# A hybrid attention and recurrence layer on eight cores: full tiles in the gated sums, value weights by pairs of blocks, a longer late group of low passes, and new orders

**Profile.** How to read it: one execution, slowest core, us unless ns; L and a number is a source line. 1 busy time by engine, 2 the same in 40 slices (tenths; PEclk the granted TensorE clock), 3 DMA queues, 4 the chain that set the end, 5 groups by cost and what they waited for, 6 DMA issues and landing times.

```text
span 184.1 us, 2938 instructions; the slowest of 8 cores (180.7 to 184.1 us)
## 1 busy us (share of the span) xinstructions
PE 166.7 (91%) x1044; PEld 139.7 (76%) x1044; DVE 138.7 (75%) x245; ACT 101.9 (55%) x165; POOL 39.2 (21%) x37
## 2 busy tenths in 40 slices
PE   0399999999999999996899999999989999999950
PEld 0267787678999989896889989988657776888730
DVE  0399933278976899969999999889899996146661
ACT  4598912368317578725657626128529725957161
POOL 4000144534100000005710504041550000251041
PEclk9999999999999999999699999999999999999995
DMA  4999994079936337508503304469990553330002
GB/s 93 275 300 311 327 319 162 0 231 296 342 149 216 120 123 241 215 0 246 214 0 114 114 5 140 130 203 324 346 350 39 171 131 114 117 116 0 2 0 57
DMA packets 10414, 30.62 MB, mean 166 GB/s; under 512 B 1440, under 2 KB 1568, under 8 KB 10400
## 3 DMA queue, kind: packets, MB, share of 16 engines
q1 hardware_dynamic: 10192, 30.04, 50.3%
q10 hardware_dynamic: 208, 0.40, 0.9%
HBM read 29.90 MB, written 0.26 MB: 164 GB/s over the span
## 4 chain that ended last, share of the span: by engine, by line
PE 77%; DVE 9%; ACT 4%; issue 3%; DMA 3%; POOL 1%; SPq 0%; POOLq 0%; ACTq 0%; DVEq 0%
PE psum L1202 15%; PE psum L1205 14%; PE psum L1208 14%; PE psum L1372 8%; PE psum L1266 7%; PE psum L1280 7%; DMA w_raw<-w_first 3%; PE psum L1384 2%; PE psum L1359 2%; PE psum L1335 2%; DVE work L1042 2%; DVE k_raw L1120 2%; PE psum L1257 2%; PE psum L1198 1%; DVE w_lo L513 1%
## 5 line engine op out<-in xcount | busy, mean ns | idle before, releaser
L682 ACT ACTIVATE w_hi<-w_raw 128x1024 fp32r<-128x1024 f32 (+2 forms) x43 | 42.5, 1005 | 21.8 <-PE psum L1280 8.0
L513 DVE TENSOR_TENSOR w_lo<-w_raw,w_hi 128x1024 fp32r<-128x1024 f32 (+2 forms) x36 | 40.8, 1150 | 7.1 <-ACT w_hi L682 7.1
L1202 PE MATMUL psum<-hT_hi,w_hi 128*128 128x264 f32 (+1 forms) x136 | 41.0, 301 | 2.0 <-DVE f L930 2.0
L1208 PE MATMUL psum<-hT_hi,w_lo 128*128 128x264 f32 (+1 forms) x136 | 40.2, 296 | 0.0
L1205 PE MATMUL psum<-hT_lo,w_hi 128*128 128x264 f32 (+1 forms) x136 | 40.2, 296 | 0.0
L513 POOL TENSOR_TENSOR w_lo<-w_raw,w_hi 128x1024 fp32r<-128x1024 f32 x7 | 16.9, 2410 | 60.0 <-ACT w_hi L682 60.0
L1202 PEld LDWEIGHTS psum<-hT_hi,w_hi 128*128 128x128 f32 (+1 forms) x136 | 25.9, 191 | 3.6 <-DVE f L930 2.2
L1205 PEld LDWEIGHTS psum<-hT_lo,w_hi 128*128 128x128 f32 (+1 forms) x136 | 25.9, 191 | 1.1
L1208 PEld LDWEIGHTS psum<-hT_hi,w_lo 128*128 128x128 f32 (+1 forms) x136 | 26.0, 191 | 0.7
L1372 PE MATMUL psum<-aT,xk 128*128 128x256 f32 (+2 forms) x80 | 20.7, 396 | 0.1
L1202 PE MATMUL psum<-w_hi,hT_hi 128*128 128x512 f32 (+1 forms) x32 | 13.8, 430 | 7.7 <-ACT w_hi L682 7.7
(11 more groups left out here) (193 smaller groups left out, 275.7 us busy)
## 6 DMA issues: line engine op xcount, KB each, us to landing
w_raw<-w_chunks SPq DMA_DIRECT2D x42, 512.0 KB, 6.5
xk<-tokens_k SPq DMA_DIRECT2D x8, 320.0 KB, 7.7
xT<-tokens_t SPq DMA_DIRECT2D x8, 264.0 KB, 8.2
w_raw<-w_first SPq DMA_DIRECT2D x4, 256.0 KB, 6.3
w_raw<-w_ik SPq DMA_DIRECT2D x1, 288.0 KB, 12.2
consts<-t_consts SPq DMA_DIRECT2D x1, 278.5 KB, 12.2
kcos<-t_kcos SPq DMA_DIRECT2D x1, 264.0 KB, 13.9
ksin<-t_ksin SPq DMA_DIRECT2D x1, 264.0 KB, 14.6
```

The lines of the kernel that those rows point to most:

```text
L513: return eng.tensor_tensor(low_part(c), raw(c), high_part(c).bitcast(F32), ALU.subtract)
L682: act.activation(high_part(c), raw(c), ACT.Copy).then_inc(whi.sem, 1)
L1202: pe.matmul(dst, a_hi, m_hi, start=first, stop=False)
L1208: return pe.matmul(dst, a_lo, m_hi, start=False, stop=last)
```

**Timings so far.**

| what | before |
| --- | --- |
| median of 3 runs | 187.37 us (186.33 to 187.6) |
| the profiled execution: its time, its span | 186.14 us, 184.1 us |
| TensorE busy | 166.7 us (91%), 1044 matmuls |
| TensorE loading weights (beside it) | 139.7 us (76%) |
| VectorE busy | 138.7 us (75%) |
| ScalarE busy | 101.9 us (55%) |
| GpSimd busy | 39.2 us (21%) |
| chain that ended last | TensorE 77%, VectorE 9%, ScalarE 4% |
| TensorE's granted clock, mean of the span | 0.981 |
| stretch 66 to 92 us: TensorE busy, granted clock | 23.92 us, 0.93 |
| stretch 92 to 118 us: TensorE, VectorE busy | 25.99 us, 25.57 us |
| stretch 118 to 140 us: TensorE, VectorE busy | 21.33 us, 20.15 us |
| stretch 156 to 176 us: TensorE, VectorE busy | 19.85 us, 8.91 us |
| TensorE's idle time ended by w_hi, f and k_lo | 7.7 us, 2.0 us, 0.6 us |

**Reference program.**

```python
h = concat(meta, x)                      # 16 + 512 tokens, 1024 wide
proj = rms_norm(h, g) @ w_in             # aq ak av ag iq ik iw hq hf hi hg
# group A: an indexer scores every causal key, each query keeps 128 keys,
# and attends to them and to the 16 meta tokens
score = sum_heads(relu(qi @ ki.T) * iw); sel = top_k(score, 128)
o_attn = softmax(q @ k[sel].T * scale) @ v[sel]
# group B: gated linear recurrence, f = lb + (1 - lb) * sigmoid(hf)
#   state_t = f_t * state_(t-1) + outer(1 - f_t, hi_t); o_t = state_t.T @ silu(hq_t)
mixed = concat(rms_norm(o_attn) * silu(ag), rms_norm(o_hgrn) * silu(hg))
y = rms_norm(h + mixed @ w_out, final_norm)[:, 16:]
```

**Patch.** Rows 64 to 127 of the last tile of tokens are zero in memory instead of a copy, the matching rows of `aT` are set to zero by GpSimd, and G multiplies all five tiles with 128 rows. `hi` does nothing on even blocks and takes two blocks on odd ones, with four G buffers instead of two. In o1 the low passes of blocks 2 to 7, not 4 to 7, come after the last high pass; their number is the same. All five lists are reordered, and GpSimd's low parts of hq 0, hg 2, ag 2 and o1 0 go to VectorE. TensorE's, VectorE's and GpSimd's lists are shown; those of ScalarE and of the loads are reordered to suit.

```diff
-LOADED, SPLIT, XBUFS = 11, 8, 4
+LOADED, SPLIT, XBUFS, GBUFS, LATE = 11, 8, 4, 4, 2
...
 PE_PLAN = """
-av 0 0, av 3 0, av 1 0, av 0 1, av 3 1, av 1 1, av 0 2, av 3 2, av 1 2, av 0 3, av 1 3, av 2 0, av 3 3, av 2 1
-av 0 4-5, av 1 4-5, av 2 2, av 3 4, av 0 6-7, ms, av 1 6, av 2 3, ikw 0-2, R 0, R 1, ikw 3-7, av 1 7, av 4 0, ikT
-av 4 1, av 2 4, av 3 5-6, av 4 2, av 3 7, av 4 3-7, av 2 5-6, hf 1 1 0-1, av 2 7, hf 1 1 2-7, hf 2 0 0-7, hf 1 0 0
-kiT, hf 1 0 1, hf 2 1 0-7, iq 0-3, hf 1 0 2-7, hf 3 1 0-5, iq 4-5, hf 3 1 6-7, hf 3 0 0-4, iq 6-7, hf 3 0 5-7, hq 0-5
-qT iq, hq 6-7, hf 0 0 0-3, qT hq, index 0, index 1, hf 0 0 4-5, index 2, index 3, hf 0 0 6-7, hf 0 1 0, ak 0 1 0-5
-ak 2 0 0-1, hf 0 1 1-7, ak 2 0 2, ak 0 1 6, ak 2 0 3, ak 0 1 7, ak 2 0 4-5, ak 2 1 0-7, ak 2 0 6-7, ak 1 0 0-2
-ak 3 0 0-2, aq 0-1, piece 0, aq 2, ak 3 0 3-7, ak 1 0 3-6, aq 3, ak 1 0 7, ak 0 0 0-2, aT 0, ak 0 0 3-4, aT 1, aT 2
-piece 1, aT 3, piece 2, ak 0 0 5-6, piece 3, ak 0 0 7, aq 4-7, ak 1 1 0-7, piece 4, piece 5, ak 3 1 0-1, qT aq
-piece 6, ak 3 1 2-7, G 0, hg 0-7, G 1, qT hg, hi 0, G 2, hi 1, G 3, score 1, hi 2, G 4, score 3, hi 3, G 5, score 0
-hi 4, G 6, score 2, hi 5-6, G 7, probT 0, probT 1, hi 7, probT 2, probT_own, pv 0, pv 1, ag 0-1, pv 2, probT 3, mixHT
-ag 2-3, pv 3, pv_own, ag 4-7, o1 0-2, asum, qT ag, o0 0-1, mixAT, o0 2-3, o1 3, o0 4-7, o1 4-7
+av 1 0, av 0 0, av 3 0, av 1 1, av 0 1, av 3 1, av 1 2, av 0 2, av 2 0, av 0 3, av 1 3, av 2 1-2, av 3 2, av 0 4
+av 1 4, av 0 5, av 1 5, av 2 3, av 0 6, av 1 6, av 0 7, av 1 7, ms, av 2 4-5, av 4 0-1, av 2 6, av 4 2-4, R 0, R 1
+av 2 7, av 3 3, av 4 5-6, ikw 0-7, av 4 7, av 3 4-5, ikT, av 3 6-7, iq 0-7, hf 3 1 0-5, hf 3 0 0-7, qT iq, kiT
+hf 3 1 6, hf 1 0 0, hf 3 1 7, hf 1 0 1, hq 0-2, hf 1 1 0, index 0, hf 2 0 0-1, index 1, hf 1 1 1, index 2, index 3
+hf 1 0 2-3, hq 3, hf 2 0 2-3, hq 4, hf 1 1 2-3, hq 5, hf 1 1 4, hq 6, hf 1 1 5-6, hf 2 0 4, hq 7, hf 1 0 4-7, hf 1 1 7
+hf 2 0 5-7, qT hq, hf 2 1 0-7, hf 0 1 0-5, hf 0 0 0-6, hf 0 1 6-7, hf 0 0 7, ak 1 0 0-3, ak 0 1 0-3, ak 1 1 0
+ak 1 0 4-6, ak 1 1 1-7, ak 1 0 7, ak 0 1 4-6, piece 0, ak 0 1 7, ak 0 0 0-7, ak 3 0 0-1, aT 2, aT 0, aT 3, piece 1
+aq 0, piece 2, aq 1, aT 1, piece 3, piece 4, aq 2, piece 5, aq 3-6, piece 6, aq 7, ak 2 0 0, ak 2 1 0-1, ak 3 0 2, G 0
+G 1, G 2, qT aq, ak 2 1 2-5, ak 3 0 3-4, score 1, ak 3 0 5, hg 0, ak 3 0 6-7, ak 2 1 6-7, hg 1, ak 2 0 1-3, ak 3 1 0-7
+ak 2 0 4-7, hg 2-4, score 0, hg 5-7, G 3, qT hg, hi 0-1, G 4, hi 2-3, G 5, score 3, G 6, score 2, G 7, hi 4-5, probT 0
+probT 1, hi 6-7, probT 2, pv 1, pv 0, probT_own, ag 0-1, probT 3, pv 2, ag 2-3, pv 3, pv_own, ag 4-5, mixHT, ag 6-7
+asum, qT ag, mixAT, o0 0-3, o1 0-2, o0 4-7, o1 3-7
 """
...
 DVE_PLAN = """
-hT 0, lo av 0, hT 1, sq 1, lo av 1, lo av 2, hT 2, sq 2, hT 3, lo av 3, sq 3, lo av 4, sq 4, hT 4, hT 5, sq 5, lo av 5
-sq 6, hT 6, hT 7, sq 7, lo ikw 0, ms, lo hf 2, floor, floor2, ikmul, lo hf 3, ikvar, lo hf 0, lo hf 1, iktwo, lo iq 1
-lo iq 0, mulf 1 1, mulf 2 0, kiT, lo hq 1, own av, mulf 2 1, gate 2, lo iq 2, lo hq 2, mulf 1 0, mulf 3 1, lo iq 3
-gate 1, rope iq, mulf 3 0, lo hq 3, lo ak 1, lo ak 2, qT iq, gate 3, qT hq, index 0, lo ak 0, index 1, mulf 0 0
-index 2, lo hg 3, index 3, lo ak 3, summed, mulf 0 1, find 0, take 0, find 1, gate 0, lo aq 0, take 1, find 2, take 2
-find 3, sums, take 3, decays, qinf, find 4, piece 0, take 4, find 5, take 5, gated 0, lo aq 2, gated 1, find 6
-gated 2, piece 1, gated 3, piece 2, gated 4, take 6, gated 5, piece 3, find 7, take 7, find 8, take 8, find 9, rope aq
-piece 4, take 9, piece 5, lo hg 0, piece 6, qT aq, find 10, take 10, find 11, take 11, find 12, krope 1, take 12
-find 13, take 13, find 14, take 14, find 15, take 15, qT hg, krope 3, ksplit 1, biases, ksplit 3, krope 0, score 1
-krope 2, lo ag 1, ksplit 0, score 3, ksplit 2, lo ag 0, lo ag 3, score 0, lo o0 0, lo o0 1, score 2, lo o0 2, lo o1 2
-hnorm, mix 1, mixlow 1, lo o1 1, attn, lo o0 3, asum, qT ag, mix 0, mixlow 0, lo o1 3, final 0, yrest, final 1, final 2, scaled
+hT 0, lo av 0, hT 1, sq 1, lo av 1, lo av 2, hT 2, lo av 3, sq 2, hT 3, sq 3, hT 4, sq 4, lo av 4, sq 5, hT 5, lo av 5
+hT 6, sq 6, hT 7, sq 7, lo iq 1, ms, lo iq 3, lo iq 2, lo iq 0, floor, lo ikw 0, floor2, lo hf 2, ikmul, lo hf 1
+own av, ikvar, lo hf 0, lo hf 3, iktwo, rope iq, lo hq 1, mulf 3 0, lo hq 0, qT iq, mulf 3 1, kiT, lo hq 2, lo hq 3
+gate 3, index 0, lo ak 0, index 1, lo ak 2, index 2, lo ak 1, index 3, mulf 1 0, lo ak 3, mulf 1 1, mulf 2 0, summed
+gate 1, qT hq, mulf 2 1, find 0, take 0, find 1, gate 2, mulf 0 0, mulf 0 1, take 1, find 2, take 2, gate 0, find 3
+take 3, find 4, take 4, sums, piece 0, decays, qinf, lo aq 0, lo aq 2, gated 0, find 5, gated 1, take 5, gated 2
+piece 1, gated 3, piece 2, gated 4, find 6, piece 3, take 6, piece 4, find 7, piece 5, gated 5, krope 1, piece 6
+take 7, find 8, take 8, find 9, take 9, ksplit 1, rope aq, find 10, take 10, find 11, take 11, find 12, take 12, qT aq
+lo hg 0, find 13, take 13, find 14, take 14, find 15, take 15, biases, krope 0, score 1, lo hg 2, ksplit 0, lo hg 3
+score 0, lo ag 2, lo ag 1, qT hg, krope 3, krope 2, ksplit 3, lo ag 0, ksplit 2, score 3, lo ag 3, lo o0 0, score 2
+lo o0 1, lo o0 3, lo o0 2, hnorm, lo o1 1, lo o1 0, attn, mix 1, lo o1 2, asum, mixlow 1, qT ag, lo o1 3, mix 0
+mixlow 0, final 0, yrest, final 1, final 2, scaled
 """
 POOL_PLAN = """
-floor, ownT, norm, rotations, ikrs, lo hq 0, lo aq 1, kzero, lo hg 2, lo aq 3, lo hg 1, krope 1, krope 0, krope 3
-krope 2, lo ag 2, hnorm, lo o1 0, asum, final 0, scaled
+floor, ownT, norm, rotations, ikrs, kzero, lo aq 3, lo aq 1, krope 1, krope 0, lo hg 1, krope 3, krope 2, hnorm, asum
+final 0, scaled
 """
...
@@ -340,7 +342,7 @@
             aT = sb("aT", [P, len(TILES), GH * OWN], where=r)
             with ExitStack() as inner:
                 E = sb("E", [P, LEVELS, GH, OWN], where=inner)
-            G = sb("G", [P, 2, GH * OWN], where=r)
+            G = sb("G", [P, GBUFS, GH * OWN], where=r)
         with ExitStack() as r:
             mixT = sb("mixT", [P, KC, 2 * OWN], F32R, where=r)
         region1 = sb("region1", [P, 11 * GH * OWN])
@@ -430,7 +432,7 @@
         s_lowsum, s_bias, s_bias2 = sem("s_lowsum"), sem("s_bias"), sem("s_bias2")
         s_attn, s_asq, s_asum, s_ars, s_foldrs = (sem(n) for n in ("s_attn", "s_asq", "s_asum", "s_ars", "s_foldrs"))
         s_kzero, s_kend = sem("s_kzero"), sem("s_kend")
-        s_aTown = sem("s_aTown")
+        s_aTown, s_aTpad = sem("s_aTown"), sem("s_aTpad")
         pv = signal("s_pv", keys(ON_PE, "pv"))
         lows = signal("s_low", keys(ON_ACT, "low"))
         s_yadd, s_ysq, s_yrest, s_ygain, s_yrs, s_yout, s_yleft, s_yms, s_lowrows = (
@@ -525,8 +527,8 @@
         sums = keys(ON_PE, "G")
         assert sums == [s[4] for s in PROJ if s[1] == BY_SUM] == list(range(KC))
 
-        for k in sums[2:]:
-            assert ON_PE.index(("proj", *SUM, k - 2)) < ON_PE.index(("G", k))
+        for k in sums[GBUFS:]:
+            assert ON_PE.index(("proj", *SUM, (k - GBUFS) // KQ * KQ + KQ - 1)) < ON_PE.index(("G", k))
 
         block = ctx.enter_context(nc.Block())
 
@@ -597,6 +599,9 @@
                     pool.tensor_tensor(rs_x[:, 0:4], ms_x[:, 0:4], half, ALU.pow).then_inc(s_rstd, 1)
                     r = TILES[3][1]
                     pool.tensor_tensor(rs_of(3, r), ms_x[0:r, 4:5], mhalf[0:r, 0:1], ALU.pow).then_inc(s_rstd, 1)
+                    pool.wait_ge(s_rstd, 2)
+                    pool.memset(aT[OWN:P, OWNT - 1:OWNT + 1, :], 0.0).then_inc(s_aTpad, 1)
+                    pool.wait_ge(s_aTpad, 1)
                 elif kind == "lo":
                     take_low(pool, step[1:]).then_inc(wlo_pool.sem, 1)
                 elif kind == "ownT":
@@ -762,6 +767,7 @@
                     i = step[1]
                     r = TILES[i][1]
                     act.wait_ge(s_rstd, 2)
+                    act.wait_ge(s_aTpad, 1)
                     tr.wait_full(act, step)
                     act.activation(aT[0:r, i, :], bank(tr, step)[0:r, 0:GH * OWN], ACT.Copy, scale=rs_of(i, r))\
                         .then_inc(tr.freed(step), 1)
@@ -775,7 +781,7 @@
 
                     k = step[1]
                     tr.wait_full(act, step)
-                    act.activation(G[:, k % 2, :], bank(tr, step)[:, 0:GH * OWN], ACT.Copy, scale=gain_x[:, k:k + 1])\
+                    act.activation(G[:, k % GBUFS, :], bank(tr, step)[:, 0:GH * OWN], ACT.Copy, scale=gain_x[:, k:k + 1])\
                         .then_inc(tr.freed(step), 1)
                 elif kind == "qexp":
                     act.wait_ge(s_b, 1)
@@ -1216,6 +1222,9 @@
                     if k in (0, KC // 2):
                         mixlo.wait(pe, 1 if k == 0 else 0)
                 elif g == BY_SUM:
+                    if k % KQ == 0:
+                        return None, chunk_of(g, k)
+                    tr.wait_freed(pe, ("G", k - 1))
                     tr.wait_freed(pe, ("G", k))
                 elif g in OWN_ONLY or i == OWNT:
```

(51 more changed lines are left out.)

**Predicted.** TensorE was taken as the bound, busy 166.7 of 184.1 us. Full tiles 2.0 + pairs 0.6 + orders 1.5 + end 0.4 - moved low parts 0.5 = 4.0 us gained, so 183.4 us, range 181.0 to 186.8.

**After the run.** Slower: a run takes 0.97% more time than it did.

The changed kernel took 188.68 us, the median of 5 runs (188.36 to 189.36). The kernel before took 186.91 us in its 5 runs (186.16 to 187.6). The ratio is 1.0097, with a 95% interval of 1.0056 to 1.0139. The forecast was 183.4 us.

What follows compares the result with a forecast made beforehand.

Steps and rivals of the forecast that it cites:

- the new orders: TensorE's 1.99 us wait for f, near 86 us: more independent products there in the new order, counted as 1.5 us gained.
- the strongest way to the other side: Moved low parts delay selection rounds and key rotations; late scores, TensorE waits some 5 us, 189.5 us; slower by over 1%: 0.11.
- the low parts moved to VectorE: Four low parts, 1.2 us each, from GpSimd to VectorE, full from 92 to 140 us; charged as 0.5 us lost.
- The zero rows: G steps: full tiles need no tile-size crossing, 0.10 to 0.15 us each, two by eight steps; taken as 2.0 us gained.
- the pairs: Pairing blocks turns seven visits to the 64-column matmuls into four, 0.2 us each; 0.6 us gained.
- The tail: At the end, one high and two low units move behind o0's end, so VectorE's queue clears 0.4 us sooner.

**Why the prediction was wrong.**

**The main cause of the outcome.** The change is slower because its new lists finish the projection of the last attention keys at 129.2 us instead of 121.3 us. The transfer that fetches their swapped rows, for the rotation, is issued at 130.73 us instead of 121.86 us and is used 9.5 us after that, behind weight loads that fill the DMA engines. The rotation then takes some 1.6 us more, by my estimate, than if VectorE and GpSimd did not slow each other in it. TensorE waits 2.6 to 3.4 us for the keys on all cores (0 to 0.6 us before) and then runs partly at 1.2 GHz on six of eight cores. With that one transfer left out of the changed kernel, and every list as it was, the time was 183.48 us, 1.35% under the 186.14 us of the kernel before in the same rounds; by the two ratios that is 2.3%, 4.3 us, less than the changed kernel. The new lists on the old code took 1.9% more than the kernel before; the new code on the old lists took 0.5% less.

**The step that failed: the new orders were counted as a gain of 1.5 us.** They cost 1.5% on the new code, 2.8 us. The forecast took TensorE's wait of 1.99 us for f, the forget gates, near 86 us as one that the new order would largely cover, since it saw more independent products there. The wait is still 1.8 us on every core, and in both kernels the granted clock over 66 to 92 us is 0.93 on three of the eight cores and 1.00 on the rest. VectorE's list puts long work ahead of f again, now a scan of 3.37 us beside a low part on GpSimd:

```profile
78.63 2.40 POOL L515 TENSOR_TENSOR w_lo<-w_raw,w_hi 128x1024 fp32r<-128x1024 f32 x1 [3.95 <-ACT w_hi L687]
78.65 3.37 DVE L1028 TENSOR_TENSOR_SCAN f<-f,small 128x464 f32<-128x464 f32 x1
...
82.61 0.76 DVE L936 TENSOR_TENSOR f<-psum,R 128x264 f32<-128x264 f32 x2
```

The same scan took 1.12 us at 73.50 us, with no such part on GpSimd. And the addition that stood there before, 2.87 us long with a low part of 2.38 us started 0.06 us ahead of it, takes 0.68 us in the changed kernel. So the long operation is short work that meets GpSimd's, in both kernels: the new order took one such meeting away and made another, 2.2 us long against a wait of 1.8 us. No run moved that low part, so this is read from the traces and not tested.

And the forecast never followed the keys through the new list. It named the mechanism as the strongest way to the other side, scores that come late, a wait of TensorE and a lowered clock, at 189.5 us, which is what happened within 0.8 us. But it gave a time slower by over 1% a chance of 0.11 and one within 1% 0.19, and took the reason to be the low parts moved to VectorE. That reason is false: VectorE stood idle 1.7 us and then 2.8 us ahead of the rotation. The delay came from TensorE's own order (7.9 us), from ScalarE's (1.0 us) and from the flight of the transfer.

**The zero rows and the pairs: the sum held, its parts did not.** The forecast was 2.0 us for full tiles in the G steps (the products of raw tokens with their weights) and 0.6 us for fewer visits to the value weights. Full tiles alone shortened the eight G steps by 1.55 us, from 20.75 to 19.2 us. In the changed kernel, on the two cores whose clock stayed up there, the G steps took 18.5 us and the matmuls with the value weights 4.4 us instead of 5.0 us: 2.25 + 0.6 = 2.85 us less, where 2.6 us were forecast. So the zero rows were put too high by 0.45 us, and the fewer visits, with 0.7 us in the G steps and 0.6 us in the other matmuls, too low by 0.7 us. The 0.6 us came with the new lists on the old code as well. What reached the end on the old lists was less: full tiles alone gave 0.4% (0.9922 to 1.0003), all the code 0.5%, since ScalarE's copies then came late by up to 1.9 us. On the new lists without the late transfer the time was 1.35% under the kernel before. The Trainium skill's page "TensorEngine Tiling (Array Packing)", section "Key Properties", says that changing the tiling mode drains TensorE; the idle 0.33 us of the loader at each crossing before, and none inside a G step of full tiles, agree with it.

**The tail: wrong sign.** The forecast was that moving one unit of high passes and two of low passes behind o0, the other half of the output projection, would clear VectorE's queue 0.4 us sooner. Instead the last part starts 0.92 us after TensorE's end, not 0.46 us, on every core. VectorE's addition took 1.60 to 1.62 us on all eight cores, where it took 0.68 us before. GpSimd's product now starts first: at 178.23 us against VectorE's 178.44 us on the core shown. Before, VectorE was first by 0.01 us, and it was GpSimd that took long, 1.80 us instead of 1.28 us:

```profile
177.05 1.80 POOL L641 TENSOR_TENSOR fb<-y,fb 64x512 f32<-64x512 f32 x1 [7.15 <-DVE y L1172]
```

The low passes alone did what was forecast: with the new code on the old lists the last part started 0.10 us after TensorE's end, 0.36 us sooner. The step that failed is the high unit. Behind o0 it makes the row that VectorE adds come later, so that GpSimd starts first; with the new lists on the old code the start was 1.16 us after TensorE's end. The Trainium skill's page "SBUF — State Buffer", section "SBUF: two separate sides", says that a VectorE operation with two SBUF inputs and a GpSimd operation that reads SBUF take turns on one shared port pair, whoever starts first keeping it to its end. The trace agrees: VectorE ended 0.55 us after GpSimd, and the loser is the engine that starts second in both kernels.

**The low parts moved to VectorE: charged at 0.5 us, no such cost seen** at the main wait.

**The sum.** In place of 2.0 + 0.6 + 1.5 + 0.4 - 0.5 = 4.0 us of gain, the traces show 2.85 us less work for TensorE, 0.2 us less wait for f, 0.46 us more tail, 2.8 us more idle time from 136 to 150 us (2.90 less 0.10, means of eight cores), 1.2 us of work lost to the clock there and 0.4 us from 164 to 176 us (mean of eight; two cores have it). That is a loss of 1.8 us, and the medians differ by 1.8 us. The agreement is closer than such means deserve: waits of 1.0 us for k_raw on five cores are new, and waits of 1.5 us for a low part on five cores are gone.

**What stays open.** No list that issues the transfer much earlier was made to work: the one try, two G steps moved behind the keys, issued it 1.1 us earlier in the mean of the cores and opened waits of 1.1 and 1.9 us elsewhere. So the 183.5 us is the time with the transfer and its share of the rotation left out, and not one that a complete kernel has reached. How much of the 4.3 us is the late issue and how much the meeting of VectorE and GpSimd was not measured apart.

**What to carry to other kernels.**

A new order is judged by following each late product to its user, through every queue and transfer on the way, with the latency that the transfer shows in the old trace; here four issues of 33 KB took 9.0 us among weight loads, and the order issued them 8.9 us later. Work taken off the bottleneck engine is real only where the engines that feed it have room: 2.8 us less work gave 0.5% at the end on the old lists. And work in front of a wait may be covering another: moving it shifts the idle time and saves nothing.

**What the runs showed of the hardware that I had not expected.**

- One TensorE wait of about 3 us cost up to 1.7 us more in granted clock on a core: 0.66 over 145 to 150 us, with matmuls of 0.42 us instead of 0.28 us. Two of the eight cores, with waits of 2.7 and 2.8 us, kept a clock of 1.00 from 136 to 150 us.
- The order in which VectorE and GpSimd start decides who pays: VectorE's addition took 0.68 us when it started 0.01 us ahead of GpSimd's product, and 1.62 us when it started 0.21 us behind it. The rotation showed the same, with 1.84 and 1.69 us instead of 0.70 us.
- A small transfer between rows of on-chip memory, in four issues of 33 KB, took 5.0 to 5.1 us from issue to first use on all eight cores with the DMA engines 0.16 to 0.37 busy, and 9.0 to 9.9 us with weight loads filling them (0.96 to 1.01), in the same execution.
